# Seven-product weight sums by accumulating transfers, with another product order and turned signs

### What is the reference?

```python
def squared_relu_mlp(h, w1, w2):
    return jnp.square(jax.nn.relu(h @ w1)) @ w2

def reference(x, mix_norm, ffn_norm, w_ffn_in, w_ffn_out, ...):
    ...
        x = x + squared_relu_mlp(rms_norm(x, ffn_norm[layer]), w_ffn_in[layer], w_ffn_out[layer])
    return rms_norm(x, final_norm)
```

### What does the change do?

The weight sums are made by DMA transfers from GpSimd's queue that add to their destination, not by GpSimd's tensor_tensor; M5 and M7 take their addends from the weights in device memory, M6 and M3 from SBUF. The products run as M1, M5, M2, (M4 of the pair before), M6, M3, M7. The weights of M6, M7 and M4 are negated when split, so M1, M6, M7 and M4 accumulate in one PSUM bank that is read out between them; M2 and M3 accumulate no longer into the banks of M1 and M5 as before: M2 has a bank, M5 and M3 share one. ScalarE now copies M1, M5, M6 and M4 out, VectorE adds M2, M3 and M7. Eight semaphores for the reloaded input become two.

```diff
-    for j in range(PAIRS_FB):
-        order += [(j, "M1"), (j, "M5"), (j, "M6")] + [(j - 1, "M4")] * (j > 0) + [(j, "M2"), (j, "M7"), (j, "M3")]
-    return order + [(PAIRS_FB - 1, "M4")]
+    for j in range(PAIRS_FB - 1):
+        order += [(j, "M1"), (j, "M5"), (j, "M2")] + [(j - 1, "M4")] * (j > 0) + [(j, "M6"), (j, "M3"), (j, "M7")]
+    j = PAIRS_FB - 1
+    return order + [(j, "M1"), (j, "M5"), (j - 1, "M4"), (j, "M6"), (j, "M2"), (j, "M7"), (j, "M3"), (j, "M4")]
...
             def sum_weights(fb, j):
...
-                    pool.tensor_tensor(product_raw(fb, j, to), a, b, ALU.add).then_inc(up_sum, 1)
...
+                def quarter(u, second):
+                    return weights[u].rearrange("p (m two c) -> p two m c", two=2, c=P)[:, second]
+
+                def add(to, of):
+                    i = SUMS.index(to)
+                    pool.dma_start(product_raw(fb, j, to), of, accum_op=ALU.add).then_inc(up_sum[i], 16)
+
+                if pair:
+                    x_last = x + AT[j - 1, "M5"] if j else x - PRODUCTS + AT[PAIRS_FB - 1, "M5"]
+                    pool.wait_ge(up_ready, x_last + 1)
+                    pool.wait_ge(up_sum[SUMS.index("M6")], 16 * pair)
+                pool.dma_start(product_raw(fb, j, "M5"), quarter(u2, 0)).then_inc(up_first, 16)
+                pool.wait_ge(raw_landed[LAND[u2][0]], 16 * landing(u2))
+                add("M7", quarter(u1, 0))
+                pool.wait_ge(up_first, 16 * (pair + 1))
+                add("M5", quarter(u2, 1))
+                pool.wait_ge(up_sum[SUMS.index("M5")], 16 * (pair + 1))
                 pool.wait_ge(up_ready, x + AT[j, "M1"] + 1)
-                put_sum("M6", "M5", "M1")
-                pool.wait_ge(up_sum, count + 3)
+                add("M6", product_raw(fb, j, "M5"))
+                pool.wait_ge(up_sum[SUMS.index("M6")], 16 * (pair + 1))
                 pool.wait_ge(up_ready, x + AT[j, "M2"] + 1)
-                put_sum("M3", "M6", "M2")
+                add("M3", product_raw(fb, j, "M6"))
...
+                    if name == "M6":
+                        pe.wait_ge(q_kept, pair + 1)
+                        product(fb, j, name, 0, False, lambda m: summed(0, m), t2_ready)
+                    if name == "M3":
+                        pe.wait_ge(r_kept, pair + 1)
+                        product(fb, j, name, 2, False, lambda m: right(2 * m + 1))
+                    if name == "M7":
+                        pe.wait_ge(u_kept, pair + 1)
+                        product(fb, j, name, 0, False, lambda m: summed(1, m), t3_ready)
+                    if name == "M4":
+                        pe.wait_ge(c22_made, pair + 1)
+                        product(fb, j, name, 0, False, lambda m: summed(2, m), t4_ready)
...
-                    act.wait_ge(up_sum, len(SUMS) * pair + SUMS.index(name) + 1)
-                act.copy(blocks4(product_w(x, 0)), product_raw(fb, j, name)).then_inc(up_hi, 1)
+                    act.wait_ge(up_sum[SUMS.index(name)], 16 * (pair + 1))
+                act.activation(blocks4(product_w(x, 0)), product_raw(fb, j, name), ACT.Copy,
+                               scale=-1.0 if name in MINUS else 1.0).then_inc(up_hi, 1)
...
+                if name in MINUS:
+                    dve.scalar_tensor_tensor(out=lo, in0=raw_w, scalar=-1.0, in1=hi, op0=ALU.mult,
+                                             op1=ALU.subtract).then_inc(up_ready, 1)
+                else:
+                    dve.tensor_tensor(lo, raw_w, hi, ALU.subtract).then_inc(up_ready, 1)
...
-                        dve.tensor_tensor(c22, c21, up_ps(j, 1), ALU.add).then_inc(v_made, 1)
-                    if name == "M6":
-                        dve.tensor_tensor(c12, c21, up_ps(j, 2), ALU.subtract).then_inc(u_made, 1)
+                        dve.tensor_tensor(c11, c11, up_ps(j, 1), ALU.add).then_inc(q_read, 1)
...
+                        dve.tensor_tensor(c12, c12, up_ps(j, 2), ALU.add).then_inc(c12_made, 1)
...
+                        dve.tensor_tensor(c22, c22, up_ps(j, 0), ALU.add).then_inc(c22_made, 1)
```

More of the change, by code:

```diff
@@ L90 @@
 C_MLP0 = C_OUT0 + KT
-C_K1 = C_MLP0 + 2 * KT * FB
+C_K1 = C_MLP0 + KT * FB
 PAIRS_FB = KT // 2
@@ L96 @@
 SUMS = ("M5", "M7", "M6", "M3")
+MINUS = ("M6", "M7", "M4")
 HALF_SLOTS = 2 * SLOTS
@@ L229, in trunk @@
         m_at = place()
-        M = sb("M", [P, 13184])
+        M = sb("M", [P, 13440])
         PS = ctx.enter_context(nc.psum_tensor("PS", [P, 8, BANK], F32))
@@ L269, in trunk @@
         c2 = [m(c_at + WIN * (2 + i), WIN) for i in (0, 1)]
-        SQ1, SS2 = c1, m(0, WIN)
+        SQ1, SS2 = [m(12160 + WIN * i, WIN) for i in (0, 1)], m(0, WIN)
         scaled = [m(c_at + WIN * (4 + i), WIN) for i in (0, 1)]
@@ L361, in trunk @@
         xp_landed = [sem(f"xp_landed{i}") for i in range(KT)]
-        x_again = [sem(f"x_again{i}") for i in range(KT)]
+        x_again = [sem(f"x_again{i}") for i in (0, 1)]
         const_landed, const_set, rot_landed = sem("const_landed"), sem("const_set"), sem("rot_landed")
@@ L389, in trunk @@
             sem("xt_added"), sem("xt_sq"), sem("xt_sd"), sem("xt_inv"), sem("xg_ready"))
-        up_hi, up_ready, up_done, up_sum = sem("up_hi"), sem("up_ready"), sem("up_done"), sem("up_sum")
-        q_kept, c11_read, u_made, v_made = sem("q_kept"), sem("c11_read"), sem("u_made"), sem("v_made")
-        c22_made, x_made = sem("c22_made"), sem("x_made")
+        up_hi, up_ready, up_done = sem("up_hi"), sem("up_ready"), sem("up_done")
+        up_first, up_sum = sem("up_first"), [sem(f"up_sum{i}") for i in range(len(SUMS))]
+        q_kept, r_kept, u_kept, q_read = sem("q_kept"), sem("r_kept"), sem("u_kept"), sem("q_read")
+        c12_made, c22_made, c21_made, x_made = sem("c12_made"), sem("c22_made"), sem("c21_made"), sem("x_made")
         diff_made, first_hi, first_ready = sem("diff_made"), sem("first_hi"), sem("first_ready")
@@ L476, in _ @@
             for k in range(KT):
-                pool.dma_start(X[:, k, :], x_in[k, :, PRE:S]).then_inc(x_again[k], 16)
+                pool.dma_start(X[:, k, :], x_in[k, :, PRE:S]).then_inc(x_again[k // 4], 16)
             def sum_weights(fb, j):
-                x = PRODUCTS * fb
-                def put_sum(to, a, b):
-                    a, b = product_raw(fb, j, a), product_raw(fb, j, b)
-                    pool.tensor_tensor(product_raw(fb, j, to), a, b, ALU.add).then_inc(up_sum, 1)
-                for u in up_units(fb, j):
-                    pool.wait_ge(raw_landed[LAND[u][0]], 16 * landing(u))
@@ L489, in sum_weights @@
[L489 to L495, removed]
+                x, pair, (u1, u2) = PRODUCTS * fb, PAIRS_FB * fb + j, up_units(fb, j)
+                def quarter(u, second):
+                    return weights[u].rearrange("p (m two c) -> p two m c", two=2, c=P)[:, second]
@@ L694, in _, with product @@
             t1, t2 = slice(HALO, HALO + HW), slice(HALO + HW, HWIN)
-            def product(fb, j, name, bank, start, hi, lo, ready=None):
+            def product(fb, j, name, bank, start, of, ready=None):
                 x = PRODUCTS * fb + AT[j, name]
@@ L702, in product @@
                         pe.wait_ge(ready, m + 1)
-                    for i, (w, b) in enumerate(((0, hi(m)), (0, lo(m)), (1, hi(m)))):
+                    hi, lo = of(m)
+                    for i, (w, b) in enumerate(((0, hi), (0, lo), (1, hi))):
                         last = pe.matmul(up_ps(j, bank), product_w(x, w)[:, P * m:P * (m + 1)], b,
@@ L707, in product, with left, right, summed @@
                 last.then_inc(up_done, 1)
-            def up_m4(fb, j):
-                pe.wait_ge(c22_made, PAIRS_FB * fb + j + 1)
-                product(fb, j, "M4", 2, False, lambda m: T_hi[:, 2, m, :], lambda m: T_lo[:, 2, m, :], t4_ready)
+            def left(k):
+                return G_hi[:, k, t1], G_lo[:, k, t1]
+            def right(k):
+                return G_hi[:, k, t2], G_lo[:, k, t2]
+            def summed(i, m):
+                return T_hi[:, i, m, :], T_lo[:, i, m, :]
@@ L714, in _ @@
             for fb in range(FB):
-                for j in range(PAIRS_FB):
+                for j, name in ORDER:
                     pair = PAIRS_FB * fb + j
[L717 to L736, removed]
@@ new lines, in _ @@
+                    c = C_MLP0 + KT * fb
+                    if name == "M1":
+                        if j >= 2:
+                            pe.wait_ge(c21_made, pair - 1)
+                        product(fb, j, name, 0, True, lambda m: left(2 * m), first_ready)
+                    if name == "M5":
+                        if j == 1:
+                            pe.wait_ge(unit_read, c)
+                        if j >= 2:
+                            pe.wait_ge(c12_made, pair - 1)
+                        product(fb, j, name, 2, True, lambda m: right(2 * m), first_ready)
@@ new lines, in _ @@
+                    if name == "M2":
+                        if j >= 2:
+                            pe.wait_ge(q_read, pair - 1)
```

(80 more changed lines are left out.)

### What did one profiled run look like?

How to read it: one execution, slowest core, us unless ns; L and a number is a source line. 1 busy time by engine, 2 the same in 40 slices (tenths; PEclk the granted TensorE clock), 3 DMA queues, 4 the chain that set the end, 5 groups by cost and what they waited for, 6 DMA issues and landing times.

```text
span 981.8 us, 14885 instructions; the slowest of 8 cores (977.5 to 981.8 us)
## 1 busy us (share of the span) xinstructions
PE 968.1 (99%) x6086; PEld 915.3 (93%) x6086; DVE 622.5 (63%) x862; ACT 458.6 (47%) x728; POOL 105.1 (11%) x97
## 2 busy tenths in 40 slices
PE   8999999999999999999999999999999999999997
PEld 7899999999989999999999999999988899978885
DVE  5676677666867635763477446766543375579886
ACT  5612233334546512571157213753433454579975
POOL 0000000010133012401232014300000010000000
PEclk9999999999999999999999999999999999999999
DMA  8421111242112420242023212232153191287995
GB/s 263 165 66 43 55 54 65 65 162 75 44 47 83 129 87 22 86 130 84 24 86 118 99 44 65 68 127 86 65 180 115 59 301 57 68 294 248 339 319 186
DMA packets 32515, 114.73 MB, mean 117 GB/s; under 512 B 3920, under 2 KB 5072, under 8 KB 32320
## 3 DMA queue, kind: packets, MB, share of 16 engines
q1 hardware_dynamic: 29808, 103.30, 32.1%
q0 software_dynamic: 2496, 10.47, 3.4%
q10 hardware_dynamic: 144, 0.02, 0.0%
HBM read 113.25 MB, written 0.52 MB: 116 GB/s over the span
## 4 chain that ended last, share of the span: by engine, by line
PE 93%; DMA 3%; DVE 2%; ACT 1%; issue 0%; SPq 0%; ACTq 0%; DVEq 0%
PE PS L535 41%; PE PS L704 20%; PE PS L548 18%; PE PS L808 5%; DMA raw<-weights 3%; PE PS L880 2%; PE PS L540 2%; PE PS L870 1%; PE PS L857 1%; PE PS L855 1%; PE PS L590 1%; DMA M<-x_in 1%; DVE more L1339 0%; PE PS L617 0%; PE PS L614 0%; PE PS L603 0%
## 5 line engine op out<-in xcount | busy, mean ns | idle before, releaser
L1006 ACT CAST W_hi<-raw 128x1024 fp32r<-128x1024 f32 x92 | 96.1, 1050 | 152.9 <-PE PS L535 110.1
L535 PE MATMUL PS<-A_hi,W_hi 128*128 128x320 f32 x640 | 146.0, 309 | 0.0
L535 PE MATMUL PS<-A_lo,W_hi 128*128 128x320 f32 x640 | 145.8, 309 | 0.0
L535 PE MATMUL PS<-A_hi,W_lo 128*128 128x320 f32 x640 | 145.7, 309 | 0.0
L1339 DVE TENSOR_TENSOR W_lo<-raw,W_hi 128x1024 fp32r<-128x1024 f32 x92 | 112.1, 1221 | 45.4 <-ACT W_hi L1006 44.2
L535 PEld LDWEIGHTS PS<-A_lo,W_hi 128*128 128x128 f32 x640 | 107.1, 188 | 0.0
L535 PEld LDWEIGHTS PS<-A_hi,W_lo 128*128 128x128 f32 x640 | 107.0, 188 | 0.0
L535 PEld LDWEIGHTS PS<-A_hi,W_hi 128*128 128x128 f32 x640 | 106.9, 188 | 0.0
L991 ACT CAST W_hi<-raw 128x512 fp32r<-128x512 f32 x96 | 56.1, 620 | 80.5 <-PE PS L535 35.5
L1564 DVE TENSOR_TENSOR W_lo<-raw,W_hi 128x512 fp32r<-128x512 f32 x96 | 69.1, 737 | 38.0 <-ACT W_hi L991 38.0
L1669 DVE TENSOR_TENSOR M<-PS,R 128x640 f32<-128x640 f32 x32 | 26.4, 825 | 103.3 <-PE PS L535 103.3
(11 more groups left out here) (282 smaller groups left out, 2073.3 us busy)
## 6 DMA issues: line engine op xcount, KB each, us to landing
raw<-weights SPq DMA_DIRECT2D x140, 512.0 KB, 3.4
X<-weights SPq DMA_DIRECT2D x29, 512.0 KB, 11.3
in_g<-weights SPq DMA_DIRECT2D x18, 512.0 KB, 10.2
M<-bias_in POOLq DMA_DIRECT2D x13, 320.0 KB, 5.1
X<-x_in SPq DMA_DIRECT2D x8, 320.0 KB, 9.2
X<-x_in POOLq DMA_DIRECT2D x8, 320.0 KB, 8.9
M<-x_in SPq DMA_DIRECT2D x8, 192.0 KB, 8.9
M<-rot POOLq DMA_DIRECT2D x1, 1024.0 KB, 6.0
```

The source lines that it names most:

```text
L535: last = pe.matmul(PS[:, pair_of(c) + half, 0:width], w[:, P * k:P * (k + 1)], x[:, k, first + width * half:first + width * (half + 1)], s ...
L1006: act.copy(w_part(u, 0), landed_at(u)).then_inc(w_hi, 1)
```

### How fast was the old version?

| what | before |
|---|---|
| time, median of 3 runs | 984.58 us (984.03 to 985.27) |
| the profiled execution's own time | 983.62 us |
| its span, slowest core | 981.8 us (cores 977.5 to 981.8) |
| TensorE matmul busy | 968.1 us (99%) |
| VectorE busy | 622.5 us (63%) |
| ScalarE busy | 458.6 us (47%) |
| GpSimd busy | 105.1 us (11%) |
| software DMA queue (GpSimd's) | 2,496 packets, 10.47 MB |

### What happened to the run time?

Slower: a run takes 8.4% more time than it did.

| what | changed kernel | kernel before, same chip |
|---|---|---|
| time, median | 1,068.14 us (1,065.77 to 1,068.54) | 984.92 us (984.03 to 985.44) |
| ratio | 1.084, 95% interval 1.0821 to 1.0860 | |
| span of the slowest core | 1,066.7 us | 981.8 us |

The kernel is 8.4% slower, by 83 us. A few executions of this and the following runs were slowed on one die, whatever the kernel; the ranges and the ratios leave them out, the medians do not (without the slowed one the median here is 1,067.74 us).

The account below looks back on a forecast made before the run. The prediction took TensorE to bound the kernel: 6 us of new waiting in the last pairs of the blocks, less 2.3 us of waits given back, put it near 988 us, range 981 to 1008, with slower at 0.48.

Parts of the forecast that it names:

- TensorE bounds the kernel and at most 2.3 us are to be had there: TensorE, busy 99% of the span, keeps its matmuls; new order and read-outs can give back only up-stage waits, about 2.3 us.
- Three transfers of about 5.1 us in series, 15.3 us a pair: Up stage: M5 copy, M5 addition and M6 addition follow one another through memory, 15.3 us against 12.3 us of products.
- The lead of five split products covers most of what the chain falls behind, and 6 us of waiting are left in the last pairs of the blocks: Splits lead by about 8.75 us; the chain falls behind about 9 us per block, leaving 1 to 2 us waiting each.
- A late sum stops only the product that needs it: Not stated in the forecast, which put TensorE's waiting, about 1 to 2 us, in the last pair of each block.
- The clock: No term in the forecast, which took matmuls to start 0.14 to 0.15 us apart, about 12.3 us per seven products.
- Landing within 4 us as the way to 982.3 us: Strongest way to not slower: the sums' chain fits the pair, 2.3 us of waits go; faster 0.22, same 0.30.
- Six microseconds a transfer would cost some 25 us: Variant of the sums' chain: with 6 us per transfer instead of 5.1 us, the cost would be some 25 us.

### Why was the prediction wrong?

The main cause: the weight sums became transfers that land after 4.2 to 6.2 us (medians by kind), and these stand in series with one another and with the splits, so that a pair's sums come 17.3 to 20.7 us after those of the pair before, where TensorE needs 12.3 us for the pair's products. With the sums put back on GpSimd and the rest of the change kept, the kernel took 989.35 us beside 984.53 us for the kernel before, so 79 of the 83 us are theirs. With M5 and M7 still by transfers (48 of the 80), but M5's issued a pair ahead, and M6 and M3 on GpSimd, it took 985.78 us beside 982.42 us; with the same 48 transfers in series it took 1,024.22 us. So for these it is the series and not the traffic; for the 32 others it was not tried.

That the kernel gets slower was the likeliest outcome of the forecast and came true; of the size, 3 us forecast and 83 us measured, it had next to nothing.

- **TensorE bounds the kernel and at most 2.3 us are to be had there: right, and optimistic.** With the sums on GpSimd those waits are gone, and 5 us of others came: 2.8 us at the start of the down stages and 2.4 us before the norm's spread. The rest of the change alone costs 0.5%.
- **Three transfers of about 5.1 us in series, 15.3 us a pair: right in kind, 2 us short.** In the shortest rounds the trace has some 4.5 us until M6's sum has landed, 6.2 us for M5's copy, 5.5 us for its addition and the issues between them, 17.5 us; the longest round took 20.7 us.
- **The lead of five split products covers most of what the chain falls behind, and 6 us of waiting are left in the last pairs of the blocks: this step failed.** Some 84 us were lost in the four up stages, 21 a block, and the wait before M7 stood in the first pair of every block already (4.6, 1.3, 2.3 and 1.2 us) and in each of the 16 pairs. The lead was not there to spend, as the code and the timelines have it; no run with more slots was made. The split weights have six half slots, handed out in product order, so M1's weights are split five products ahead, but M6's sum can start only then, and M3's only when M6's has landed. M1's split, the two transfers, M3's split and the next M1's split form a chain of their own. Moving M5's two transfers a pair ahead left some 17.4 us from pair to pair and the kernel at 1,048.10 us; with transfers for M6 and M3 alone it took 1,039.64 us. A period longer than 12.3 us that returned with every pair was not absorbed by five products; it delayed each pair.
- **A late sum stops only the product that needs it: assumed without being said, and wrong.** ScalarE splits and reads out in one stream. It waited for the sum of the next pair's M5, which runs two products behind M7, and the read-out that TensorE wanted for M7 stood behind it: 45.8 us of waits before M7, whose weights were there. With the read-outs ahead of the splits two executions took 1,049.18 and 1,061.34 us, so that order is worth some 7 to 19 us and is not the main part.
- **The clock was not in the sum at all: left out, but not a second loss beside the waiting.** Around waits of 1.7 to 4.6 us the granted clock fell from 2.4 to 1.2 GHz, and the matmuls stood 0.27 us apart for some microseconds, where they stood 0.15 us apart. The Trainium skill, "TensorE: Matmul & The Clock Gate", section "HAM oscillation — how this bites in real kernels", tells of a loop in which each wait for a DMA throttles the clock, so that the next matmuls run at half rate; this trace agrees in the main, with 0.86 to 0.95 of full clock in the four up stages and 1.00 in the down stages between them, though a wait of 2.2 us was not followed by a fall. TensorE was busy 30 us longer with the same matmuls, on top of 54 us of more waiting; but only some 4 to 5 us of slowed matmuls stand in the chain of work that ended last (an estimate from its rows, 3.48 us for 12 matmuls where 2.04 us is full pace, and twice 7.09 us for 36 where 5.55 us is). By that chain, the others ran beside transfers that set the time.
- **Landing within 4 us as the way to 982.3 us: it did not come about,** since no kind of the sums' transfers had a median under 4.2 us. It would hardly have been enough: with M6 and M3 alone by transfers, each with a median of 4.2 us, the kernel still took 1,039.64 us.
- **Six microseconds a transfer would cost some 25 us: wrong by the same step.** The transfers for M5 did take 6.2 us, and the loss was 83 us. The 25 us do not follow from the forecast's own terms either: three times 5.7 us less a lead of 8.75 us, in four blocks, makes some 33 us.

### What carries over to other kernels?

An operation that is off the critical path as a 1.5 us instruction can come onto it as a transfer: count not its cost but the whole loop from one buffer's release to the next, with every landing in it, and compare that with the time the consumer takes per round. Where the loop was longer, the lead did not help here, and shortening one loop only showed the next one; the transfers from device memory, with those for M5 issued a round ahead and the other sums back on GpSimd, took 985.78 us and were as good as free. Where waits break up a busy TensorE, expect slower matmuls around them, but count only those on the chain that ends last: here some 4 to 5 of 30 us.

### What did the runs show of the hardware?

- The same 256 KB transfers for M5 (copy and addition) had a median of 6.2 us to landing in the changed kernel, with 80 such transfers in all for the sums, and 4.3 us with 48, M5 a pair ahead and M6 and M3 on GpSimd. There too 25 of the 32 had another of these transfers in flight beside them, so what shortened them is not shown.
- With M6 and M3 alone by transfers, none of which overlapped another, such a transfer inside SBUF landed after a median of 4.2 us, the shortest after 4.17 us and one after 7.6 us. GpSimd's own sum took 1.46 us on average.
- Falls of the clock in the changed kernel: 1.4 us after TensorE had gone on working behind a wait of 2.84 us, 0.5 us after a wait of 1.74 us, and in a wait of 4.57 us before it had ended. A wait of 2.20 us was not followed by a fall.
- The weights' own loads, 512 KB each, landed after 4.1 us beside the transfers and 3.4 us before.
